# Softmax scores on quarters of the array, constants loaded behind the first units, and the conv half of the output projection as four blocks between the x sums

## The chip, the cores and the metric

One Trainium2 chip, all 8 cores. Each core takes 64 of the 512 tokens as its own rows and computes what it needs of the others itself, so the cores never exchange data. The time is device microseconds of the slowest core, the median over runs.

## The reference, cut to what matters

```python
xn = rms_norm(h_res, attn_norm_w[l])
proj = jnp.einsum('bsd,de->bse', xn, w_in[l])          # q, k, v, gate_b, gate_c, hc
q = rope(rms_norm(q, q_norm_w[l]), cos, sin)            # 8 heads x 2 halves x 64
k = rope(rms_norm(k, k_norm_w[l]), cos, sin)
sc = jnp.where(mask, einsum('bqhcd,bkhcd->bhcqk', qi, k) * scale, -1e30)
p = softmax(sc); a = p[:, :, 0] - lam * p[:, :, 1]      # two softmaxes a head
attn = rms_norm(einsum('bhqk,bkhd->bqhd', a, v), subln_w[l]) * (1.0 - lam_init)
conv = gate_b * causal_depthwise_conv(gate_c * hc, conv_w[l])
h_res = h_res + einsum('bse,ed->bsd', concatenate([attn, conv]), w_out[l])
fn = rms_norm(h_res, ffn_norm_w[l])
h_res = h_res + einsum('bsf,fd->bsd', silu(fn @ w_gate) * (fn @ w_up), w_down[l])
```

D_MODEL is 2048, d_ff 5632, all in float32.

## The kernel before

**Units.** All weights and the two layouts of x stream through SBUF as 204 units of 1 MB (128 x 2048 floats). `ORDER` lists them: T and K (x turned, and the key weights), Q, C, H, B (queries, conv gate c, conv input, conv gate b: two blocks of four units each), X and V (x by rows, and the value weights), O (output projection), G, U, D (the FFN). `O0.2` is the third unit of block O0. SP issues one DMA a unit, in that order.

**Places.** A unit lands in one of 31 places: 14 of a ring, and others that borrow scratch regions for a time (`PLACES`). A planner, `place_units`, fixes for every unit its place and the earlier unit whose use must be over (`FREE_FROM`). SP waits for that use in order (L457, `s_used`), so one late release holds back every later unit. `s_used` counts finished steps of TensorE; `DONE` gives each unit its count.

**TensorE's order.** It streams 16 key tiles (`key_tile`, three matmuls for each product, split in high and low parts), then the Q, C, H, B units (`unit`, L1175: 64 own tokens as columns, even tiles to PSUM rows 0-63 and odd ones to 64-127; C and H also multiply the edge tokens, `edge_unit`, L1187). `SLOTS` numbers three points in each of ten units, from H0.2 to H1.3, at which attention work is put in between (`side`): the points are ahead of the unit's first two matmuls, between its halves, and ahead of its edge part. Head h's scores stand at slot 3h, its `combine` at slot 3h + 4.

**Softmax of a head.** `scores(h)`: one matmul with K = 1 adds the mask, a second multiplies `q_diag` (the two 64-wide halves of 64 queries on a block diagonal, 128 x 128) with `k_t`. VectorE takes the maximum (`peak_of`), ScalarE the exponential with its sum (`exp`), VectorE makes `share` and from it `sel`, an identity scaled by 1/sum and by -lam/sum, and `combine(h)` multiplies probs with `sel` in four matmuls, which transposes and subtracts at once; VectorE writes `a_t` (`a_out`). ScalarE works in program order, so `copy_bottom("C1")` and `edge_out("C1")` stand between exp(4) and exp(5) and hold back what follows them until C1.3 is done.

**Values.** v is never formed: `x_tile(k)` makes the x sums z = x^T a for 128 columns of D (12 matmuls), and `v_pair(p)` multiplies two of them with a V unit. `PAIR_STEPS` alternates them: X0, X1, V0, X2, V1, ... with X p for two tiles. Then come the O blocks: all conv halves first (O0.0, O0.1, O1.0, ...), the attention's normalisation beside them, then the attention halves, then the FFN.

Of the kernel before, what the change touches and what calls it, by code (L numbers as in the profile page):

```python
# [47 lines left out]
PACK_A = KEEP_AT + 1  # L48
# [9 lines left out]
X_PART = "X0 V0 X1 V1 V2 X2 V3 V4 X3 V5 V6 V7"  # L58
AFTER_X = [f"O{b}.{2 * half + m}" for half in range(2) for b in range(DB) for m in range(2)]
# [11 lines left out]
for _name in BEFORE_X:  # L71
    _n += 1
    DONE[_name] = _n
PAIR_STEPS = []
for _p in range(PAIRS + 1):
    if _p < PAIRS:
        PAIR_STEPS.append(("X", _p))
    if _p > 0:
        PAIR_STEPS.append(("V", _p - 1))
for _kind, _p in PAIR_STEPS:  # L80
    if _kind == "V" or _p % 2 == 1:
        _n += 1
        DONE[f"V{_p}" if _kind == "V" else f"X{_p // 2}"] = _n
# [4 lines left out]
BLOCKS = ["Q0", "Q1", "C0", "H0", "C1", "H1", "B0", "B1"] + [f"O{b}" for b in range(DB)]  # L88
# [4 lines left out]
def last_of(b):  # L93
    return f"{b}.{(FT if b[0] == 'D' else KT) // UK - 1}"
# [7 lines left out]
BANK.update({f"O{b}": 2 + b for b in range(DB)})  # L102
BANK.update({b: n % 6 for n, b in enumerate(BLOCKS[NTH["G0"]:])})
# [24 lines left out]
def place_units():  # L128
# [5 lines left out]
    for kind, p in PAIR_STEPS:  # L134
        wants, took = ([f"V{p}"], 1.9) if kind == "V" else ([f"X{p // 2}"], 5.4)
# [40 lines left out]
SCORE_AT = {SLOTS[3 * h]: h for h in range(HEADS)}  # L176
COMBINE_AT = {SLOTS[3 * h + 4]: h for h in range(HEADS)}
# [33 lines left out]
def build(nc, x_turned, x_rows, x_own, w_k, w_v, w_in, w_out, w_gate, w_up, w_down, pack_a, pack_b, mask_row, out):  # L211
# [44 lines left out]
    q_diag = at("q_diag", qq + 8 * K, [P, HEADS, P])  # L256
# [5 lines left out]
    v_bottom = at("v_bottom", cv, [OWN, 2, NB])  # L262
# [18 lines left out]
    resid = at("resid", res, [OWN, D])  # L281
    staged = at("staged", res, [P, PACK_B])
    mask = at("mask", res + 4 * K, [1, SEQ])
    ones_row = at("ones_row", res + 6 * K, [1, P])
# [8 lines left out]
    ident2 = col("ident2", [P, OWN])  # L293
    sel = col("sel", [P, 2, OWN])
    mask_r = col("mask_r", [1, SEQ], F32R)
    ones_r = col("ones_r", [1, P], F32R)
# [76 lines left out]
    s_zero = sem("q_diag_zeroed")  # L373
# [6 lines left out]
    s_qd = sem("q_diag_ready")  # L380
# [30 lines left out]
    s_orstd = sem("attn_rstd_made")  # L411
# [14 lines left out]
    SOURCE = {"O": w_out, "G": w_gate, "U": w_up, "D": w_down}  # L426
# [22 lines left out]
    with block:  # L449

        @block.sync
        def _(sp):
            def load(u):
# [4 lines left out]
                if PLACES[n][0] == "res" and TURN[u] == 1:  # L458

                    sp.wait_ge(s_tables, 3)  # L460
                    sp.wait_ge(s_lam, 2)
                    sp.wait_ge(s_mask, 1)
                    sp.wait_ge(s_ones_r, 1)
# [21 lines left out]
            for u in range(2, UNITS):  # L485
                load(u)
# [15 lines left out]
        def _(pool):  # L502
# [25 lines left out]
            pool.wait_ge(s_used, DONE["Q0.3"])  # L528
            pool.memset(q_diag[:, :, :], 0.0).then_inc(s_zero, 1)
# [22 lines left out]
            pool.wait_ge(s_oms, 2)  # L552
            pool.tensor_tensor(o_ssq[0:OWN, :], o_ssq[0:OWN, :], half_power[0:OWN, 0:HEADS], ALU.pow).then_inc(s_orstd, 1)
# [6 lines left out]
        def _(act):  # L560
            act.dma_start(cols[:, :], pack_a).then_inc(s_cols, 16)
            act.dma_start(staged[:, :], pack_b).then_inc(s_staged, 16)
            act.dma_start(mask[:, :], mask_row).then_inc(s_staged, 16)
# [815 lines left out]
```

## Time and profile before

| | |
|---|---|
| Time, median of 3 runs | 722.03 us (721.74 to 723.16) |
| The profiled execution: its own time, its span | 724.6 us, 723.0 us |
| Spans of the 8 cores | 709.5 to 723.0 us, core 0 the longest |
| Busy in the span: PE, DVE, ACT | 573.4 us (79%), 152.2 us (21%), 122.3 us (17%) |
| Moved by DMA | 215.99 MB, mean 299 GB/s |

All rows are of core 0. PE is TensorE's matmuls, DVE is VectorE, ACT is ScalarE, POOL is GpSimd, SPq is the queue of SP that issues the DMAs. Matmul instructions of float32 appear twice in the counts (x8 is four matmuls). A busy share over the whole span hides that the stages have different limits, so the views are read by stage.

### The profile page before, as it was taken

The page shows a single profiled execution, that of the slowest core. Times are in us where ns is not written, and L with a number is a line of the kernel's source. Part 1 is how long each engine was busy: PE and PEld are TensorE (multiplying, and loading weights), DVE is VectorE, ACT ScalarE, POOL GpSimd, SP SyncE. Part 2 cuts the span into 40 slices and gives each one's busy share as a digit, 9 for nine tenths or more (in the row PEclk, how much of TensorE's full clock was granted, in tenths as well). Part 3 has the DMA queues.
Part 4 walks back from the last instruction along what each step waited for, and adds up shares of the span by engine and source line. Part 5 has one row for each costly group of instructions (what it writes and reads, how often), then busy time and mean ns, then how long its engine had stood idle before and what let it go on. Part 6 is the DMA issues. An engine that isn't in the chain of part 4 may idle for free.

```text
span 723.0 us, 7353 instructions; the slowest of 8 cores (709.5 to 723.0 us)
## 1 busy us (share of the span) xinstructions
PE 573.4 (79%) x2654; PEld 267.4 (37%) x2654; DVE 152.2 (21%) x271; ACT 122.3 (17%) x190; POOL 26.7 (4%) x33
## 2 busy tenths in 40 slices
PE   1999999999899999999996656665666665566665
PEld 1888885233333888533322212221212121111111
DVE  2644427823332310222111000010101000000000
ACT  2533323241220431112111010000101000000000
POOL 2000000600102000000000000000000000000000
PEclk9888889899997999999889999999999999999999
DMA  7798954995069959999999999999999999999993
GB/s 198 264 325 283 330 203 144 333 338 176 0 218 330 326 189 319 326 344 348 344 346 334 340 347 346 339 342 341 343 343 344 340 339 341 349 339 338 345 341 119
DMA packets 30389, 215.99 MB, mean 299 GB/s; under 512 B 3537, under 2 KB 3537, under 8 KB 4434
## 3 DMA queue, kind: packets, MB, share of 16 engines
q1 hardware_dynamic: 29984, 214.45, 87.3%
q10 hardware_dynamic: 370, 1.08, 0.6%
q8 instruction: 22, 0.36, 0.2%
q14 instruction: 13, 0.11, 0.1%
HBM read 214.99 MB, written 0.52 MB: 298 GB/s over the span
## 4 chain that ended last, share of the span: by engine, by line
SPq 48%; PE 37%; DMA 6%; DVE 4%; issue 3%; ACT 1%; DVEq 0%; ACTq 0%
SPq L478 48%; PE bank L1049 13%; PE bank L1175 10%; DMA w_raw<-in_w_down 5%; PE bank L1239 2%; PE bank L1254 2%; PE bank L1240 2%; PE bank L1241 2%; PE bank L1187 2%; DMA w_raw<-in_w_k 2%; PE bank L1119 1%; PE bank L1111 1%; DVE rot_a L797 1%; DVE k_ssq L790 1%; PE bank L1144 1%
## 5 line engine op out<-in xcount | busy, mean ns | idle before, releaser
L1175 PE MATMUL bank<-w_raw,fn 128*64 128x512 f32 x704 | 171.6, 616 | 72.8 <-DMA w_raw<-in_w_up 37.5
L1175 PE MATMUL bank<-w_raw,hid 128*64 128x512 f32 x352 | 86.5, 611 | 50.5 <-DMA w_raw<-in_w_down 50.5
L1175 PEld LDWEIGHTS bank<-w_raw,fn 128*64 128x64 f32 x704 | 51.8, 139 | 183.6 <-issue 183.5
L602 ACT ACTIVATE bottom<-bank 64x512 f32<-64x512 f32 x38 | 22.6, 595 | 375.9 <-PE bank L1175 355.6
L1175 PE MATMUL bank<-w_raw,own 128*64 128x512 f32 x256 | 69.0, 666 | 0.0
L1175 PEld LDWEIGHTS bank<-w_raw,hid 128*64 128x64 f32 x352 | 25.5, 138 | 110.8 <-issue 110.7
L1049 PE MATMUL bank<-wh,xh 128*128 128x512 f32 x128 | 54.9, 440 | 14.6 <-ACT wh L571 14.6
L1049 PE MATMUL bank<-w_lo,xh 128*128 128x512 f32 x128 | 54.0, 431 | 0.0
L1049 PE MATMUL bank<-wh,w_lo 128*128 128x512 f32 x128 | 53.2, 424 | 0.0
L1049 PEld LDWEIGHTS bank<-wh,xh 128*128 128x128 f32 x128 | 28.2, 221 | 20.3 <-issue 14.5
L1006 DVE TENSOR_TENSOR resid<-bank,resid 64x512 f32<-64x512 f32 x8 | 5.5, 683 | 141.8 <-PE bank L1175 141.8
L1175 PE MATMUL bank<-w_raw,mix 128*64 128x512 f32 x128 | 31.3, 643 | 1.2 <-DVE mix L1000 1.2
L804 DVE TENSOR_TENSOR u_nat<-bank,bottom 64x512 f32<-64x512 f32 x11 | 7.5, 683 | 116.0 <-ACT bottom L602 116.0
L1049 PEld LDWEIGHTS bank<-w_lo,xh 128*128 128x128 f32 x128 | 27.9, 218 | 5.9
L1175 PEld LDWEIGHTS bank<-w_raw,own 128*64 128x64 f32 x256 | 17.0, 147 | 35.2 <-issue 34.5
L759 DVE TENSOR_TENSOR w_lo<-w_raw,wh 128x1024 fp32r<-128x1024 f32 x16 | 19.6, 1226 | 49.1 <-ACT wh L571 49.1
L804 DVE TENSOR_TENSOR g_nat<-bank,bottom 64x512 f32<-64x512 f32 x11 | 7.5, 683 | 104.2 <-ACT bottom L602 104.2
L1049 PEld LDWEIGHTS bank<-wh,w_lo 128*128 128x128 f32 x128 | 27.1, 212 | 5.5
L1239 PE MATMUL bank<-a_hi,rows_hi 128*128 128x512 f32 x64 | 26.0, 406 | 0.0
L1240 PE MATMUL bank<-a_lo,rows_hi 128*128 128x512 f32 x64 | 25.1, 393 | 0.0
L1241 PE MATMUL bank<-a_hi,w_lo 128*128 128x512 f32 x64 | 25.0, 391 | 0.0
L569 ACT ACTIVATE xh<-w_raw,cols 128x512 fp32r<-128x512 f32 x16 | 11.6, 723 | 49.3 <-PE bank L1049 48.8
(142 smaller groups left out, 408.5 us busy)
## 6 DMA issues: line engine op xcount, KB each, us to landing
w_raw<-in_w_gate SPq DMA_DIRECT2D x44, 1024.0 KB, 32.8
w_raw<-in_w_up SPq DMA_DIRECT2D x44, 1024.0 KB, 34.4
w_raw<-in_w_down SPq DMA_DIRECT2D x44, 1024.0 KB, 34.0
w_raw<-in_w_in SPq DMA_DIRECT2D x32, 1024.0 KB, 12.4
w_raw<-in_w_out SPq DMA_DIRECT2D x16, 1024.0 KB, 13.1
w_raw<-in_w_v SPq DMA_DIRECT2D x8, 1024.0 KB, 15.5
w_raw<-in_w_k SPq DMA_DIRECT2D x7, 1024.0 KB, 13.0
w_raw<-in_x_rows SPq DMA_DIRECT2D x4, 1024.0 KB, 10.3
```

Of the source, the lines that this page charges most:

```text
L478: sp.dma_start(dst, src).then_inc(s_raw[n], 16)
L569: act.activation(xh[k % 3][:, :], turned_x(k), ACT.Copy, scale=norm_col(k)).then_inc(s_xhi, 1)
L602: act.activation(bottom[:, n % 2, :], bank[OWN:P, BANK[b], :], ACT.Copy).then_inc(s_bottom, 1)
L759: dve.tensor_tensor(key_w(k, w_lo), key_w(k), wh[k % 3][:, :].bitcast(F32), ALU.subtract).then_inc(s_wlo, 1)
L804: dve.tensor_tensor(dst, bank[0:OWN, BANK[b], :], bottom[:, NTH[b] % 2, :], ALU.add).then_inc(s_evac, 1)
L1049: return pe.matmul(bank[:, n, :], xs[:, t * P:(t + 1) * P], w[:, b * NB:(b + 1) * NB], start=k == 0 and j == 0, stop=last)
L1175: ins = pe.matmul(bank[rows, BANK[b], :], operand[:, k, 0:OWN], w[:, kk * NB:(kk + 1) * NB], start=k < 2, stop=k >= tiles - 2)
L1187: ins = pe.matmul(bank[kk * EDGE:(kk + 1) * EDGE, EDGE_BANK[b[0]], :], own[:, k, OWN:OWN + EDGE], w[:, kk * NB:(kk + 1) * NB], start=k < U ...
L1239: pe.matmul(dst, rows_hi[m % 2][:, t, d], a_hi[:, t, :, :], start=t == 0, stop=False)
L1240: pe.matmul(dst, rows_hi[m % 2][:, t, d], a_lo[:, t, :, :], start=False, stop=False)
L1241: ins = pe.matmul(dst, lo_rows[:, t, d], a_hi[:, t, :, :], start=False, stop=t == ST - 1)
L1254: ins = pe.matmul(bank[rows, V_BANKS[h // 4], c:c + DV], z[(2 * p + kk) % 4][:, h, :], w[:, (kk * HEADS + h) * DV:(kk * HEADS + h + 1) * D ...
```

## The change

Softmax works on pairs of heads. `scores(p)` is four matmuls of 64 x 64 weights, one for each head of the pair and each half, each on its own quarter of the array, reading `q_t` and `k_t` from partitions 0-63 or 64-127 and writing rows 0-63 or 64-127 of two banks. The mask, now a 128 x 512 tile, is added by VectorE into `scored`, and maximum and exponential read that. The two halves are mixed by two VectorE operations into `mixed`, which four transposes turn (`probs_turn`). Scores of pair p stand at slot 6p, its turn at 6p + 7. `q_diag`, its memset on POOL, `sel` and `ident2` are gone.

The constants (`pack_b`, and the mask as a broadcast) are issued by SP behind T1 instead of by ACT at the start; `pack_a` has rows of 512 bytes; ACT's first table load is called for by a small activation of its own; the lambda steps stand three key tiles later.

The conv half of the output projection becomes blocks P0 to P3 of two units, issued by TensorE behind V1, V2, V4, V5 and V7 (`CONV_BEHIND`), each added into `resid` on its own; the O blocks keep the attention half. `resid` moves to the conv scratch and is loaded during the x sums; the place `res` stays a place for longer. The attention's rsqrt is a root on ScalarE and a reciprocal on VectorE, and no longer POOL's power.

```diff
-X_PART = "X0 V0 X1 V1 V2 X2 V3 V4 X3 V5 V6 V7"
-AFTER_X = [f"O{b}.{2 * half + m}" for half in range(2) for b in range(DB) for m in range(2)]
+X_PART = "X0 V0 X1 V1 P0.0 V2 P0.1 X2 V3 V4 P1.0 X3 V5 P1.1 V6 V7 P2.0 P2.1 P3.0 P3.1"
+AFTER_X = [f"O{b}.{m}" for b in range(DB) for m in range(2)]
+CONV_BEHIND = {1: ["P0.0"], 2: ["P0.1"], 4: ["P1.0"], 5: ["P1.1"], 7: ["P2.0", "P2.1", "P3.0", "P3.1"]}
...
-SCORE_AT = {SLOTS[3 * h]: h for h in range(HEADS)}
-COMBINE_AT = {SLOTS[3 * h + 4]: h for h in range(HEADS)}
+HP = HEADS // 2
+SCORE_AT = {SLOTS[6 * p]: p for p in range(HP)}
+PROBS_TURN_AT = {SLOTS[6 * p + 7]: p for p in range(HP)}
...
             for u in range(2, UNITS):
+                if ORDER[u] == "K2":
+                    sp.dma_start(staged[:, :], pack_b).then_inc(s_staged, 16)
+                    sp.dma_start(mask[:, :], mask_row[0, :].partition_broadcast(P)).then_inc(s_staged, 16)
                 load(u)
...
             act.dma_start(cols[:, :], pack_a).then_inc(s_cols, 16)
-            act.dma_start(staged[:, :], pack_b).then_inc(s_staged, 16)
-            act.dma_start(mask[:, :], mask_row).then_inc(s_staged, 16)
+            act.wait_ge(s_onecol, 1)
+            act.activation(total[:, :], ones_col[:, :], ACT.Copy).then_inc(s_warm, 1)
...
-            for c in range(2):
-                half = slice(c * DK, (c + 1) * DK)
-                act.activation(q_diag[half, :, c * OWN:(c + 1) * OWN], src[half, :, :], ACT.Copy).then_inc(s_qd, 1)
+            act.activation(q_t[:, :, :], src, ACT.Copy).then_inc(s_qt, 1)
...
+            def peak_of(p, e):
+                n = 2 * p + e
+                dve.wait_ge(s_scores, p + 1)
+                if p > 0:
+                    dve.wait_ge(s_exp, n - 1)
+                dve.tensor_tensor(scored[:, e, :], bank[:, SCORE_BANKS[e], :], mask[:, :], ALU.add).then_inc(s_scored, 1)
+                dve.wait_ge(s_scored, n + 1)
+                dve.tensor_reduce(peak[:, e:e + 1], scored[:, e, :], AX.X, ALU.max).then_inc(s_peak, 1)
+                dve.wait_ge(s_peak, 2 * n + 1)
                 dve.tensor_scalar(neg_peak[:, e:e + 1], peak[:, e:e + 1], -SCALE, None, ALU.mult).then_inc(s_peak, 1)
+            def combine(p):
+                dve.wait_ge(s_exp, 2 * p + 2)
+                dve.reciprocal(share[:, :], total[:, :]).then_inc(s_share, 1)
...
+                dve.tensor_scalar(probs[:, 1, :], probs[:, 1, :], share[:, 1:2], None, ALU.mult).then_inc(s_weighed, 1)
...
+                dve.scalar_tensor_tensor(out=mixed[:, :], in0=probs[:, 0, :], scalar=share[:, 0:1], in1=probs[:, 1, :],
+                                         op0=ALU.mult, op1=ALU.add).then_inc(s_comb, 1)
...
+            for p in range(HP):
+                peak_of(p, 0)
+                peak_of(p, 1)
+                if p > 0:
+                    a_out(p - 1)
+                combine(p)
+                if p == 0:
...
                     gate(0)
+                if p == 1:
                     gated_out(0)
+                if p == 2:
                     add_bottom(wide[0][:, :], "C1")
                     a_rest(0)
...
+                for hh in range(2):
+                    for c in range(2):
+                        dims = slice(c * DK, (c + 1) * DK)
+                        ins = pe.matmul(bank[hh * OWN:(hh + 1) * OWN, SCORE_BANKS[c], :], q_t[dims, 2 * p + hh, :],
+                                        k_t[dims, 2 * p + hh, :], start=True, stop=True)
+                ins.then_inc(s_scores, 1)
+            def probs_turn(p):
+                pe.wait_ge(s_comb, p + 1)
+                if p > 0:
+                    pe.wait_ge(s_at, p)
                 for t in range(ST):
+                    ins = pe.transpose(bank[:, COMB_BANK, t * P:(t + 1) * P], mixed[:, t * P:(t + 1) * P], ident[:, :])
+                ins.then_inc(s_aturn, 1)
...
+                    b, m = p.split(".")
+                    if m == "0":
+                        if b == "P0":
+                            pe.wait_ge(s_mixc, 2)
+                        elif b == "P3":
+                            pe.wait_ge(s_zout, KT)
+                        else:
+                            pe.wait_ge(s_evac, NTH[b])
+                    unit(p, mix, CT).then_inc(s_used, 1)
```

**TensorE, from the first scores on (`_56` is H0.2, `_43` H0.3).** Before:

```order
L1110 MATMUL bank<-mask_r,ones_r 128x512 [waits w_raw_loaded13,mask_rounded,ones_rounded,q_diag_ready,k_t_ready]
L1111 MATMUL bank<-k_t,q_diag 128x512
L1175 MATMUL bank<-w_raw_56,own 64x512 x4
L1187 MATMUL bank<-w_raw_56,own 32x512 x4
L1110 MATMUL bank<-mask_r,ones_r 128x512 [waits w_raw_loaded0]
L1111 MATMUL bank<-k_t,q_diag 128x512
L1175 MATMUL bank<-w_raw_43,own 64x512 x2
L1126 MATMUL bank<-ident,spread 128x2 [waits edge_factor_spread,k_t_ready]
L1119 MATMUL bank<-sel,probs 128x64 [waits sel_made]
L1119 MATMUL bank<-sel,probs 128x64 x3
```

After, from H0.2's matmuls on; the four score matmuls of pair 0 (L1129) stand right ahead of the first row (`_44` is C1.0):

```order
L1193 MATMUL bank<-w_raw_56,own 64x512 x4
L1205 MATMUL bank<-w_raw_56,own 32x512 x4
L1193 MATMUL bank<-w_raw_43,own 64x512 [waits w_raw_loaded0]
L1193 MATMUL bank<-w_raw_43,own 64x512
L1144 MATMUL bank<-ident,spread 128x2 [waits edge_factor_spread,k_t_ready]
L1193 MATMUL bank<-w_raw_43,own 64x512 x2
L1205 MATMUL bank<-w_raw_43,own 32x512 x4
L1129 MATMUL bank<-k_t,q_t 64x512 [waits block_taken_out,edge_rows_copied,w_raw_loaded1,scores_masked]
L1129 MATMUL bank<-k_t,q_t 64x512 x3
L1193 MATMUL bank<-w_raw_44,own 64x512 x2
L1138 MATMUL bank<-ident,mixed 128x128 [waits probs_combined]
L1138 MATMUL bank<-ident,mixed 128x128 x3
```

Between scores and the work that needs their softmax there stood one unit and a third (four slots); for a pair there stand two and a third now (seven slots), with the next pair's scores among them.

**ScalarE, around C1's copies (`bottom` and `edge` of C1).** Before:

```order
L620 ACTIVATE probs,total<-bank,neg_peak 128x512 [waits peak_steps,probs_combined] x3
L602 ACTIVATE bottom<-bank 64x512 [waits units_used,block_taken_out]
L609 ACTIVATE edge_136<-bank 128x512 [waits gated_turned]
L626 ACTIVATE a_hi<-a_t 128x4x256 [waits a_t_ready]
L620 ACTIVATE probs,total<-bank,neg_peak 128x512 [waits peak_steps,probs_combined] x3
```

After:

```order
L616 ACTIVATE probs,total<-scored,neg_peak 128x512 [waits peak_steps,probs_combined] x2
L596 ACTIVATE bottom<-bank 64x512 [waits units_used,block_taken_out]
L603 ACTIVATE edge_138<-bank 128x512 [waits gated_turned]
L616 ACTIVATE probs,total<-scored,neg_peak 128x512 [waits peak_steps,probs_combined] x2
L622 ACTIVATE a_hi<-a_t 128x4x256 [waits a_t_ready]
```

Three exponentials stood behind the copies, and the rounding `a_hi` ahead of them; the four of pairs 2 and 3 stand behind them now, with `a_hi` between the pairs.

**SP's queue, units 54 to 60 (the numbers name places).** Before, V6, V7, O0.0, O0.1, O1.0, O1.1, O2.0:

```order
L478 DMA w_raw_51<-in_w_v 128x2048 [waits units_used]
L478 DMA w_raw_52<-in_w_v 128x2048 [waits units_used]
L478 DMA w_raw_53<-in_w_out 128x2048 [waits units_used]
L478 DMA w_raw_54<-in_w_out 128x2048 [waits units_used]
L478 DMA w_raw_55<-in_w_out 128x2048 [waits units_used]
L478 DMA w_raw_67<-in_w_out 128x2048 [waits units_used]
L478 DMA w_raw_56<-in_w_out 128x2048 [waits units_used]
```

After, P1.0, X3, V5, P1.1, V6, V7, P2.0:

```order
L477 DMA w_raw_51<-in_w_out 128x2048 [waits units_used]
L477 DMA w_raw_52<-in_x_rows 128x2048 [waits units_used]
L477 DMA w_raw_65<-in_w_v 128x2048 [waits units_used]
L477 DMA w_raw_53<-in_w_out 128x2048 [waits units_used]
L477 DMA w_raw_54<-in_w_v 128x2048 [waits units_used]
L477 DMA w_raw_67<-in_w_v 128x2048 [waits units_used]
L477 DMA w_raw_68<-in_w_out 128x2048 [waits units_used]
```

Before, unit 59 (O1.1) goes to the place that V1 held. In the changed order unit 56 (V5) goes to the place `res` (w_raw_65), which X0 held, and V1's place is next asked for by unit 59 again, which is V7.

## Rows read from the trace of the kernel before

**Rows 1.** Windows by stage: time, each engine's busy us, PEclk, DMA share, GB/s
```profile
14.50:115.00 100.50, 100.45 (x384) 83.15 (x384) 47.05 (x75) 36.17 (x53) 2.70 (x3) 0.85 0.79 265
157.00:213.00 56.00, 53.77 (x270) 20.18 (x270) 18.41 (x56) 10.85 (x22) 3.29 (x5) 0.97 0.41 147
235.00:300.00 65.00, 65.00 (x474) 51.47 (x474) 9.99 (x9) 18.88 (x22) 0.00 (x0) 0.99 0.86 289
340.00:711.00 371.00, 247.65 (x1046) 76.15 (x1042) 27.30 (x39) 28.34 (x48) 0.00 (x0) 0.99 0.99 342
```
**Rows 2.** Timeline of SP's queue: start us, us, and what it issues
```profile
225.52 3.76 SPq L478 DMA_DIRECT2D w_raw<-in_w_out  x3
257.11 0.80 SPq L478 DMA_DIRECT2D w_raw<-in_w_out  x2
```
**Rows 3.** Timeline of TensorE, start and length in us: V0, V1, the O blocks
```profile
247.49 1.97 PE L1254 MATMUL bank<-w_raw,z 128*64 128x128 f32 x32
255.05 1.97 PE L1254 MATMUL bank<-w_raw,z 128*64 128x128 f32 x32
296.40 16.65 PE L1175 MATMUL bank<-w_raw,mix 128*64 128x512 f32 x64
```
**Rows 4.** Window of the DMA's last gap, columns as in rows 1
```profile
252.00:260.00 8.00, 8.00 (x59) 6.53 (x58) 0.50 (x2) 1.38 (x2) 0.00 (x0) 1.00 0.10 27
```
**Rows 5.** Timeline of TensorE over the softmax; in brackets idle time before, and releaser
```profile
148.47 0.66 PE L1091 MATMUL bank<-ident,rot_a 128*128 128x128 f32 x4
...
157.16 0.46 PE L1110 MATMUL bank<-mask_r,ones_r 1*128 1x512 f32 x1 [0.62 <-ACT q_diag L657]
...
160.48 1.07 PE L1187 MATMUL bank<-w_raw,own 128*32 128x512 f32 x8
161.47 0.50 PE L1110 MATMUL bank<-mask_r,ones_r 1*128 1x512 f32 x1
161.90 1.12 PE L1111 MATMUL bank<-k_t,q_diag 128*128 128x512 f32 x2
162.96 1.08 PE L1175 MATMUL bank<-w_raw,own 128*64 128x512 f32 x4
...
164.21 1.08 PE L1119 MATMUL bank<-sel,probs 128*128 128x64 f32 x8
165.22 1.08 PE L1175 MATMUL bank<-w_raw,own 128*64 128x512 f32 x4
...
184.49 1.98 PE L1175 MATMUL bank<-w_raw,own 128*64 128x512 f32 x4
...
197.83 1.08 PE L1119 MATMUL bank<-sel,probs 128*128 128x64 f32 x8 [2.07 <-DVE sel L824]
...
213.28 1.94 PE L1175 MATMUL bank<-w_raw,own 128*64 128x512 f32 x8
```
**Rows 6.** Groups by line: shapes, count, busy us, mean ns, idle before
```profile
L790 DVE TENSOR_REDUCE k_ssq<-k_sq 128x8 f32<-128x512 f32 x8 | 5.4, 678 | 8.9 <-ACT k_sq L595 8.9
L966 DVE TENSOR_SCALAR wide<-wide,x_rstd 64x512 f32<-64x512 f32 x2 | 1.0, 478 | 0.2
L843 DVE SCALAR_TENSOR_TENSOR wide<-wide,x_r,wide 64x512 f32<-64x512 f32 x2 | 1.5, 742 | 0.2
L818 DVE RECIPROCAL share<-total 128x1 f32<-128x1 f32 x8 | 1.3, 160 | 4.4 <-ACT probs L620 4.4
L602 ACT ACTIVATE bottom<-bank 64x512 f32<-64x512 f32 x38 | 22.6, 595 | 375.9 <-PE bank L1175 355.6 <-PE bank L1187 20.3
L620 ACT ACTIVATE probs<-bank,neg_peak 128x512 f32<-128x512 f32 x8 | 5.5, 688 | 24.1 <-DVE neg_peak L813 24.1
```
**Rows 7.** Timeline of the start, columns as in rows 5
```profile
9.31 1.28 ACT L569 ACT_TABLE_LOAD   x1 [9.31 <-DMA cols<-in_pack_a]
13.35 1.06 ACT L571 ACTIVATE wh<-w_raw 128x1024 fp32r<-128x1024 f32 x1 [2.03 <-DMA w_raw<-in_w_k]
13.84 2.50 POOL L516 TENSOR_TENSOR rope_k<-staged 128x256 f32<-128x256 f32 x2 [11.63 <-DMA mask<-in_mask_row]
14.55 3.75 PE L1049 MATMUL bank<-wh,xh 128*128 128x512 f32 x8 [14.55 <-ACT wh L571]
```

More of the change, by code:

```diff
@@ L47 @@
 KEEP_AT = SUBLN_AT + 1
-PACK_A = KEEP_AT + 1
+PACK_A = P
+assert KEEP_AT < PACK_A
 CS_AT, QKW_AT, LAM_AT = 0, 2 * ST * DK, 2 * ST * DK + 4 * DK
@@ L86 @@
     DONE[_name] = _n
-BLOCKS = ["Q0", "Q1", "C0", "H0", "C1", "H1", "B0", "B1"] + [f"O{b}" for b in range(DB)]
+BLOCKS = ["Q0", "Q1", "C0", "H0", "C1", "H1", "B0", "B1"] + [f"{w}{b}" for w in "PO" for b in range(DB)]
 BLOCKS += [f"{w}{j}" for j in range(FB) for w in "GU"] + [f"D{b}" for b in range(DB)]
@@ L255, in build @@
     q_b = at("q_b", qq + 4 * K, [OWN, WIDTH])
-    q_diag = at("q_diag", qq + 8 * K, [P, HEADS, P])
+    scored = at("scored", qq + 4 * K, [P, 2, NB])
+    q_t = at("q_t", qq + 8 * K, [P, HEADS, OWN])
+    mixed = at("mixed", qq + 10 * K, [P, NB])
     q_sq = at("q_sq", qq + 12 * K, [OWN, WIDTH])
@@ L292, in build @@
     ident = col("ident", [P, P])
[L293 to L296, printed above, removed]
+    mask = col("mask", [P, SEQ])
     rope_k = col("rope_k", [P, 2, ST, DK])
@@ L983, in _, with add_resid @@
             gate_conv(1)
-            rows_rest(3)
+            def add_resid(b, step):
+                part = resid[:, int(b[1:]) * NB:(int(b[1:]) + 1) * NB]
+                dve.wait_ge(s_used, DONE[last_of(b)])
+                if step > 0:
+                    dve.wait_ge(s_evac, NTH[b])
+                dve.tensor_tensor(part, bank[0:OWN, BANK[b], :], part, ALU.add).then_inc(s_res, 1)
+                dve.wait_ge(s_res, step + 1)
+                dve.wait_ge(s_bottom, NTH[b] + 1)
+                dve.tensor_tensor(part, bottom[:, NTH[b] % 2, :], part, ALU.add).then_inc(s_evac, 1)
+            for kind, p in PAIR_STEPS:
+                if kind == "X" and p == 3:
+                    rows_rest(3)
+                    dve.wait_ge(s_resid, 16)
+                elif kind == "P" and p in (last_of("P0"), last_of("P1")):
+                    add_resid(p[:2], int(p[1]))
             heads = o_nat[:, :].rearrange("p (a h) -> p a h", a=2)
@@ L1163, in side, with unit @@
                     gated_turn(GATED_TURN_AT[at_step])
-            def unit(name, operand, tiles):
+            def unit(name, operand, tiles, skip=0):
                 b, m = name.split(".")
```

241 lines of the change are left out of this document (98 added, 143 removed).

## The prediction

> **What bounds the kernel now.** I read the busy shares by stage first, then SP's queue, then TensorE's timeline. Two stretches have different limits. From 340 to 711 us the DMA is 99% busy at 342 GB/s while TensorE works 248 of 371 us [rows 1]: the FFN runs as fast as its weights land, and a 1.05 MB unit takes 1.05 / 342 = 3.07 us. From 14.5 to 300 us it is the other way round. TensorE is busy throughout (53.8 of 56 us in the softmax, all of 65 us in the x sums [rows 1]), and the DMA waits, since no place for a unit comes free before TensorE has used it. In the softmax its share is 0.41 [rows 1].
>
> So the end is set where the DMA stops waiting for the last time. SP issues three units at 225.5 to 229.3 us and then nothing until 257.11 us [rows 2]: the next unit, O1.1, has its place from V1, which ends at 257.0 us (255.05 + 1.97) [rows 3]. The units in flight run out at 252 us, and the share falls to 0.10 [rows 4]. Behind that wait only small gaps remain; 145 units follow from there, nearly all at the DMA's own pace. Whatever lets TensorE reach V1 earlier brings forward the last landing by the same time. What TensorE saves behind that point is worth nothing, as its 123 us of idle time in the FFN show (371 - 248).
>
> **Softmax, what goes.** The stretch from the first scores (157.16 us) to the end of H1.3 (213.28) takes 56.1 us [rows 5]. A head's scores take 1.49 us (161.47 to 162.96), its combine 1.01 (164.21 to 165.22), and once TensorE waits 2.07 us for `sel` [rows 5]. Over eight heads: 8 x 1.49 + 8 x 1.01 + 2.07 = 22.1 us. The rest (ten units, the edge factor, the first turn of the gated rows, and a stretch after it in which a half of 1.0 us takes 1.9, so at 1.2 instead of 2.4 GHz [rows 5]) stays.
>
> **Softmax, what comes.** Four matmuls on quarters have no row. The nearest is the edge part, where four matmuls of 32 columns side by side take 0.99 us (160.48 to 161.47); one alone at full size takes 1.06 (161.90 to 162.96) [rows 5]. The bounds are 1.0, if all four run together, and 4.2, if none do. I take 1.05, as they too lie on separate parts of the array. The Trainium skill (TensorEngine Tiling (Array Packing), Tiling Modes) counts 64 x 64 as four tiles that work independently; by that the price would be one matmul's, and no row here shows the split by rows. Four transposes of 128 x 128 take 0.66 us [rows 5]. Together 4 x (1.05 + 0.66) = 6.8 us.
>
> **Softmax, the new waits.** VectorE has more to do for a pair: twice an addition and a maximum of 0.68 us, then a reciprocal of 0.16, a weighing of 0.48 and a mixing of 0.74 [rows 6], with some 0.1 us between dependent steps. From scores to turn that is about 6.8 us with the exponentials, against 8 us or more of matmuls in between, so pairs 0 and 1 are covered. Pairs 2 and 3 are not. The exponentials of pair 2 stand on ScalarE behind the copies of C1, which can't start before C1.3 ends. From there: two copies of 0.6, two exponentials of 0.69 with 0.2 for their sums, VectorE's 2.0, 0.25 to wake TensorE: 5.3 us [rows 6]. TensorE needs 2.1 us to get there (scores of pair 3, one half of H1.0). It waits 3.2 us, and everything behind the turn on its queue with it. Before, exp(5) stood in the same place, which is the 2.07 us above. Pair 3: VectorE is held by pair 2, then C1's addition (0.7) and `a_lo` (1.2, twice the columns of the 0.68 row [rows 6]), to 6.9 us; additions and maxima (3.3), an exponential (0.9), mixing (2.0) and the wake-up end at 13.4; TensorE is there at 12.0. Another 1.4 us. The stretch so gets 6.8 + 4.6 = 11.4 us in place of 22.1: **10.7 us less**. Bounds on the waits alone: 0, if ScalarE and VectorE are quicker than the rows, and 8.
>
> **Ahead of the softmax.** One `q_t` copy takes the place of two to `q_diag`, and the scores waited 0.62 us for the second [rows 5]: **0.6 us less**.
>
> **The start.** TensorE begins at 14.55 us, behind `wh`, which waits for the first 0.5 MB of key weights until 13.35 [rows 7]. The 0.5 MB of `pack_b` have landed by 13.84, when POOL starts on them [rows 7], so they shared the wires. At 342 GB/s [rows 1] they are 1.5 us, and key tiles run without a pause from there: **1.5 us less**. Bounds: 0, if the first landing is latency and not bytes; 3.3, if the weights come early enough that ScalarE is the limit, which without the 1.28 us table load would be free at 13.35 - 2.03 - 1.28 = 10.04 [rows 7]. The constants are wanted five key tiles in, so the later issue costs nothing; were that cover gone, the loss would be their 1.5 us and that of the wider mask (0.26 MB, 0.8 us).
>
> **X sums and P units.** TensorE's work is only reordered: four P units (eight units took 16.65 us, so some 2 us each [rows 3]) stand between the sums, four behind V7. In SP's queue the long wait moves from O1.1 (unit 59, behind V1) to V5 (unit 56, behind X0). X0 ends as V0 starts, at 247.5 [rows 3], so unit 56 goes out 9.6 us ahead of where 59 went; three units are 9.2 us. The gap is the same size within 1 us. Unit 59 is now V7, again behind V1, at 257.0, when the three have just landed. The next doubtful one is G0.2, which needs V7's use: V7 ends four P units later than 296.4, at some 304; from 257 on there are 15 units to land, 46 us, to 303. A gap of 1 to 3 us. I set this whole part at **0**, between 1 better and 3 worse. The attention's normalisation has only four P units (8 us) as cover, where eight half blocks were (16.65 [rows 3]); TensorE will wait some 3 us ahead of O0.0, and nothing hangs on it, as 15 units are on their way.
>
> **Sum.** 10.7 + 0.6 + 1.5 = 12.8 us. The profiled execution took 724.6 us by its own time, which gives 711.8; it lies 2.6 above the median of the runs shown (722.03), which gives 709.2.
>
> **Rivals.**
> *The quarters don't run together.* If only pairs do, scores cost 2.1: 4.2 us more, 1.1 of which come out of the wait of pair 2, so 9.7 saved and 712. If none do (4.2), 12.6 more, 3.1 out of the wait: 3.3 saved, 719. For it: no row shows a split by rows. Against: the split by columns costs nothing. 15 in 100.
> *The waits are shorter and the start gains all it can.* Without the two waits and with 3.3 at the start: 12.8 + 4.6 + 1.8 = 19.2 saved, 703. For it: before, with more steps, TensorE waited once. Against: the order on ScalarE. 14 in 100.
> *The DMA has a larger gap* at V7 or G0.2, or the start gains nothing: 3 to 5 worse, 713. 13 in 100.
> *TensorE's clock falls, and the time ends above 722.* In the key tiles the clock granted is 0.85, in the softmax 0.97, in the x sums 0.99 [rows 1]. With small matmuls and waits gone from the softmax, and full units among the x sums, the stretch from 157 to 300 us could look like the key tiles. 143 us at 0.85 instead of 0.98 would cost 143 x (0.98 / 0.85 - 1) = 22 us, and the time would be 731. It decides from a clock of 0.90 down (143 x (0.98 / 0.90 - 1) = 12.7). Against: the x sums are as dense as the key tiles and have their 0.99. The Trainium skill (TensorE: Matmul & The Clock Gate, Part 1: The HAM clock gate) says that dense matmuls on several cores of a die hold it to 13/16 of the clock; by that rule the trace agrees in the key tiles and not in the x sums. 5 in 100.
>
> **How the numbers follow.** The forecast, 707 to 712, has 53 in 100; it and the rivals make 100. The predicted time is its 709. To hold 8 in 10 the range takes in most of the first three rivals: 702 to 717, with the serial quarters (719) and the clock left out. A change under 0.2% (1.4 us) can't be told from none here: it would need the clock rival at its turning point, or quarters and start both at their worst: 2 in 100. Slower 5, faster 93.
>
> **What would show it.** First key matmul at about 13 us. Four score matmuls starting together, with 1.0 us to the unit behind them. 45 us from first scores to the end of H1.3, two waits of TensorE before turns 2 and 3, of 3.2 and 1.4 us, and none before turns 0 and 1. SP idle until X0 ends, near 234 us, and only one short gap behind it. 342 GB/s in the FFN as before. Wrong it would be if the scores start one after another, if the granted clock is under 0.9 from 155 to 290 us, or if the DMA's share falls for over 5 us behind 250.

## The result, and the profile after

The changed kernel takes 704.43 us (median of 4 runs, 700.88 to 706.82). Against the kernel before, run beside it, the ratio is 0.971 (95% interval 0.967 to 0.975), which on 722.03 is 701.3 us; that median of before leaves out a fourth run, of 745.39 us. So the change saved 20.7 us by the ratio and 17.6 by the two medians, where the prediction had 12.8, and the ratio puts the time just under the predicted range (702 to 717). The two profiled executions took 724.6 and 703.03 us, with spans of 723.0 (core 0) and 701.4 us (core 5).

In some executions of any of these kernels some pairs of cores show a mean granted clock near 0.945 where the others show 0.98, often with a longer span, so the ratios are taken over the fast executions alone, and beside each stands a *clear* median, over the runs in which every core's mean is above 0.965.

By stage, in windows of the changed kernel's profile (key tiles, first scores to the end of H1.3, FFN; columns as in [rows 1], which they answer):

```profile
14.50:115.00 100.50, 100.50 (x400) 81.54 (x401) 48.53 (x80) 35.73 (x51) 1.84 (x3) 0.89 0.81 266
152.77:196.00 43.23, 40.09 (x236) 11.14 (x232) 24.79 (x52) 10.79 (x22) 3.30 (x5) 0.96 0.50 176
320.00:690.00 370.00, 255.14 (x1052) 78.97 (x1052) 27.44 (x40) 28.30 (x48) 0.00 (x0) 0.96 0.99 340
```

The FFN runs at 340 GB/s as it did at 342. The softmax is 43.2 us long instead of 56.1, and the DMA is still idle for half of it. The key tiles show a granted clock of 0.89, where core 0 before had 0.85.

The start, ScalarE and TensorE (answers to [rows 7]): the first key matmul is at 13.21 us instead of 14.55, and no table load stands ahead of `wh`.

```profile
9.30 0.72 ACT L568 ACTIVATE xh<-w_raw,cols 128x512 fp32r<-128x512 f32 x1 [6.23 <-DMA cols<-in_pack_a]
12.02 1.06 ACT L570 ACTIVATE wh<-w_raw 128x1024 fp32r<-128x1024 f32 x1 [1.99 <-DMA w_raw<-in_w_k]
```
```profile
13.21 3.75 PE L1065 MATMUL bank<-wh,xh 128*128 128x512 f32 x8 [13.21 <-ACT wh L570]
```

TensorE over the softmax (answers to [rows 5]):

```profile
152.77 1.09 PE L1129 MATMUL bank<-k_t,q_t 64*64 64x512 f32 x8
153.79 1.94 PE L1193 MATMUL bank<-w_raw,own 128*64 128x512 f32 x8
...
162.01 0.66 PE L1138 MATMUL bank<-ident,mixed 128*128 128x128 f32 x4
162.60 1.08 PE L1193 MATMUL bank<-w_raw,own 128*64 128x512 f32 x4
...
182.42 0.75 PE L1138 MATMUL bank<-ident,mixed 128*128 128x128 f32 x4 [3.11 <-DVE mixed L830]
183.10 1.97 PE L1193 MATMUL bank<-w_raw,own 128*64 128x512 f32 x4
185.01 1.63 PE L1205 MATMUL bank<-w_raw,own 128*32 128x512 f32 x8
...
190.54 0.63 PE L1138 MATMUL bank<-ident,mixed 128*128 128x128 f32 x4
...
198.91 0.43 PE L1157 MATMUL bank<-ident,wide 64*128 64x64 f32 x4 [1.01 <-DVE wide L851]
```

The last row is the second turn of the gated rows, which is used below to mark the end of this stretch. Four score matmuls leave 1.02 us to the unit behind them (152.77 to 153.79), four transposes 0.59. TensorE waits 3.11 us at the turn of pair 2 and hardly at that of pair 3; behind the first of these a half unit takes 1.97 us, so it runs at 1.2 GHz for a moment. The groups that the waits were made from (VectorE and ScalarE, answers to [rows 6]) cost what the rows of before gave:

```profile
L616 ACT ACTIVATE probs<-scored,neg_peak 128x512 f32<-128x512 f32 x8 | 5.7, 717 | 9.3 <-DVE neg_peak L817 9.3
L813 DVE TENSOR_TENSOR scored<-bank,mask 128x512 f32<-128x512 f32 x8 | 5.5, 688 | 7.1 <-PE bank L1129 7.1
L815 DVE TENSOR_REDUCE peak<-scored 128x1 f32<-128x512 f32 x8 | 5.5, 686 | 0.8
L830 DVE SCALAR_TENSOR_TENSOR mixed<-probs,share 128x512 f32<-128x512 f32 x4 | 3.0, 752 | 0.6 <-DVE probs L826 0.5
```

SP's queue, V0, and the window around the last gap (answers to [rows 2], [rows 3], [rows 4]):

```profile
203.17 0.33 SPq L477 DMA_DIRECT2D w_raw<-in_x_rows  x1
227.41 0.33 SPq L477 DMA_DIRECT2D w_raw<-in_w_v  x1
```
```profile
227.66 1.97 PE L1272 MATMUL bank<-w_raw,z 128*64 128x128 f32 x32
```
```profile
222.00:230.00 8.00, 8.00 (x60) 6.51 (x59) 0.13 (x1) 3.17 (x3) 0.00 (x0) 0.94 0.81 283
```

SP is idle until X0 ends, as predicted, and V0 starts at 227.66 us, 19.8 us ahead of core 0 before. From V0 to the end of the span it is 473.7 us; before it was 475.5. So nearly all of the 21.6 us lies ahead of V0, and the question is why that part gave more than 12.8.

### The profile page after: what moved, and what is told of

It is laid out like the page before. It is cut to its first block, busy times and chain, and to the rows that moved or that the text cites. A ratio compares the mean times of both kernels' runs of the same rounds, so it can differ in the third digit from the quotient of the medians.

```text
span 701.4 us, 7289 instructions; the slowest of 8 cores (691.2 to 701.4 us)
## 1 busy us (share of the span) xinstructions
PE 559.1 (80%) x2614; PEld 257.2 (37%) x2614; DVE 162.8 (23%) x273; ACT 125.3 (18%) x196; POOL 22.7 (3%) x31
## 4 chain that ended last, share of the span: by engine, by line
SPq 41%; PE 39%; DMA 11%; DVE 4%; issue 3%; ACT 1%; DVEq 0%; ACTq 0%
SPq L477 41%; PE bank L1065 13%; PE bank L1193 12%; DMA w_raw<-in_w_gate 5%; DMA w_raw<-in_w_down 5%; PE bank L1257 2%; PE bank L1258 2%; PE bank L1272 2%; PE bank L1259 2%; PE bank L1205 2%; DMA w_raw<-in_w_k 1%; DVE rot_a L798 1%; DVE k_ssq L791 1%; PE bank L1162 1%; PE bank L1107 1%
## 5 line engine op out<-in xcount | busy, mean ns | idle before, releaser
L1193 PE MATMUL bank<-w_raw,fn 128*64 128x512 f32 x704 | 173.8, 626 | 69.2 <-DMA w_raw<-in_w_up 37.0
L1193 PE MATMUL bank<-w_raw,hid 128*64 128x512 f32 x352 | 88.2, 622 | 45.4 <-DMA w_raw<-in_w_down 45.2
L596 ACT ACTIVATE bottom<-bank 64x512 f32<-64x512 f32 x42 | 24.9, 594 | 368.4 <-PE bank L1193 346.6
L1193 PE MATMUL bank<-w_raw,own 128*64 128x512 f32 x256 | 65.2, 638 | 0.0
L994 DVE TENSOR_TENSOR resid<-bank,resid 64x512 f32<-64x512 f32 x12 | 8.2, 682 | 164.6 <-PE bank L1193 164.6
L1065 PEld LDWEIGHTS bank<-wh,xh 128*128 128x128 f32 x128 | 27.4, 215 | 18.9 <-issue 13.2
## 6 DMA issues: line engine op xcount, KB each, us to landing
w_raw<-in_x_rows SPq DMA_DIRECT2D x4, 1024.0 KB, 15.9
```

The lines of the kernel that those rows point to most:

```text
L596: act.activation(bottom[:, n % 2, :], bank[OWN:P, BANK[b], :], ACT.Copy).then_inc(s_bottom, 1)
L1065: return pe.matmul(bank[:, n, :], xs[:, t * P:(t + 1) * P], w[:, b * NB:(b + 1) * NB], start=k == 0 and j == 0, stop=last)
L1193: ins = pe.matmul(bank[rows, BANK[b], :], operand[:, skip + k, 0:OWN], w[:, kk * NB:(kk + 1) * NB], start=k < 2, stop=k >= tiles - 2)
```

## The experiments

Twelve kernels, four on each of three chips (called chips 1 to 3 here), each beside runs of the kernel before on the same chip. The clear medians of before agree across the three (715.1, 715.3, 714.1), and so do those of the changed kernel (695.4, 694.6).

| kernel | median us, all runs | ratio to before, 95% | clear median us (runs) |
|---|---|---|---|
| before, chips 1, 2, 3 | 717.42, 715.45, 718.5 | | 715.1 (6), 715.3 (10), 714.1 (7) |
| changed again, chip 1 | 695.46 | 0.972 (0.968 to 0.976) | 695.4 (5) |
| changed again, chip 3 | 694.45 | 0.967 (0.962 to 0.973) | 694.6 (5) |
| constants first, chip 1 | 698.12 | 0.977 (0.972 to 0.982) | 697.5 (3) |
| conv units last, chip 1 | 698.41 | 0.974 (0.969 to 0.979) | 698.1 (1) |
| the same, own banks, chip 3 | 694.5 | 0.967 (0.962 to 0.973) | 694.5 (4) |
| softmax alone, chip 2 | 700.49 | 0.979 (0.977 to 0.981) | 699.4 (1) |
| before, no wait for `sel`, chip 3 | 711.72 | 0.995 (0.991 to 0.999) | 711.2 (8) |
| turns later, chip 1 | 698.86 | 0.977 (0.972 to 0.981) | none |
| places, chip 2 | 694.64 | 0.970 (0.968 to 0.973) | 694.3 (5) |
| turns later and places, chip 2 | 695.95 | 0.972 (0.967 to 0.976) | 690.2 (3) |

**Both kernels again.** No edit.

> The changed kernel, nothing edited: how far one execution lies from the next, and whether the granted clock that the first profile showed belongs to the change. If the change raised the clock (first profile: 0.89 and 0.94 in the key tiles on the two dies, where before they had 0.85 and 0.91), the key tiles show that again, on both dies. If the higher clock was the chance of one execution, one die or both fall back to about 0.85, the spans of the cores differ from the first profile's by up to 8 us in the key tiles, and the median of the runs comes out 2 to 5 us above 703.

> The changed kernel, nothing edited, beside the runs of this call: 0.971 to 0.973 of the time before. In the softmax the cores that show 1.2 GHz behind the turn of pair 2 have no wait at the turn of pair 3, and those that don't show it wait about 1.6 us there, so that the stretch from first scores to second gated turn is 46.1 us in both; one further slow stretch anywhere else makes it 47.7.

> The kernel before, nothing edited: its profile where the granted clock is as high as in the second profile of the changed kernel (0.98 to 0.99 over the span). If the extra gain is the change's own, the stretch from the first scores to the second turn of the gated rows stays near 59 to 60 us at that clock too (46.1 after), the DMA still has 5 us or more of idle time between 235 and 290 (0 to 1.4 us after), and the spans lie 17 us above those of the changed kernel. If it was the clock of two unequal executions, that stretch comes out near 57, and the spans within 13 us.

The last is one run, 715.62 us, its slowest core 714.1; the profiled run of the changed kernel on chip 1 is 695.47, slowest 693.9. The key tiles of core 0, first before, then changed (columns as in [rows 1]):

```profile
14.50:101.00 86.50, 86.50 (x380) 71.58 (x379) 45.15 (x73) 34.84 (x51) 0.56 (x1) 1.00 0.89 299
```
```profile
14.50:101.00 86.50, 86.50 (x373) 71.37 (x373) 43.38 (x71) 34.96 (x49) 1.85 (x3) 1.00 0.93 308
```

Both have the full clock there, so the 0.85 against 0.89 of the first pair of profiles was no part of the change; neither branch of the first expectation had foreseen that. These two executions compare at equal clocks, if on different chips. Between 235 and 290 us the DMA of the kernel before is idle for 2 to 7 us, by core, where 5 or more was expected. The ratio on chip 3, 0.967, is below the 0.971 to 0.973 expected, but they lie within its interval. As means over the eight cores: first key matmul 13.9 us before, 12.6 after; first scores 147.3 and 145.15; from there to the second turn of the gated rows 60.9 and 46.5; from there to V0 28.2 and 27.4; from V0 to the end 472.0 and 471.4. The gain is 2.15 + 14.4 + 0.8 + 0.6 = 17.9 us. In the first pair of profiles the second term is the same (61.0 and 46.5). The slowest core gains 20.2, as in these two executions it lay 5.8 us above the mean before and 3.5 after.

**The parts apart.** *Constants first:*

```diff
-                if ORDER[u] == "K2":
-                    sp.dma_start(staged[:, :], pack_b) ...
+            act.dma_start(staged[:, :], pack_b) ...     # behind cols, with the mask
```

> The changed kernel with the rope tables and the mask issued first again, by ScalarE's queue, as before; all else as changed (ScalarE's table is still loaded early). If the start is worth what the prediction took (1.5 us) and no more, the first key matmul stands near 14 us instead of 12.5, and the time rises by 1 to 2 us, to about 705. If more of the unexpected 8 us comes from the start (the key tiles after it run quicker too, the clock granted in them with them), the time rises by 4 us or more, and the key tiles show a lower clock or pauses. If the end does not follow the start at all, no difference.

It is 2.1 us slower by the clear medians, 2.7 by the others, so the start is worth somewhat more than 1.5. The first key matmul moved from 12.6 to 15.8 us as a mean over the cores. On core 0 `wh` starts at 14.30 us, behind a wait for the weights:

```profile
14.30 1.06 ACT L569 ACTIVATE wh<-w_raw 128x1024 fp32r<-128x1024 f32 x1 [4.96 <-DMA w_raw<-in_w_k]
```

where the unedited kernel has it at 12.50 with 2.76. The table load is done by then in both, so it is the constants' transfers that delay the weights. (Here they are 0.79 MB, as the mask is the wide one; between before and after the first matmul moved by 1.3 us, near the predicted 1.5.)

*Conv units last:*

```diff
-X_PART = "X0 V0 X1 V1 P0.0 V2 P0.1 X2 V3 V4 P1.0 X3 V5 P1.1 V6 V7 P2.0 P2.1 P3.0 P3.1"
+X_PART = "X0 V0 X1 V1 V2 X2 V3 V4 X3 V5 V6 V7 P0.0 P0.1 P1.0 P1.1 P2.0 P2.1 P3.0 P3.1"
```

> The changed kernel with all eight conv units of the output projection behind V7: the sums over x and the values stand in their old order, and the unit behind the long wait of SP is a conv unit. Theory A (the extra gain was made by TensorE ahead of the first value unit: shorter waits, a higher clock) expects no difference, within 1.5 us, as the same unit number waits for the same end of X0. Theory B (the extra gain is the new order, the term that the prediction set at nothing) expects 5 us or more to be given back, about 709, with a gap of the DMA of over 5 us between 225 and 245.

The same edit puts all eight P units into `CONV_BEHIND[7]`. By the median of six runs it is 3 us slower, between the two theories; but two of the six (706.87 and 731.48) lie far above the rest, the middle of the other four is 696.9 us, 1.5 above the changed kernel, and the intervals of the two ratios overlap. Its trace names a cost of the edit's own: three of the blocks share a bank, so two of them waited 1.9 us each for the one ahead to be added, which the old O blocks never did. With a bank for each (`BANK.update({"P0": 5, "P1": 4, "P2": 3, "P3": 2})`, and without those waits):

> All conv units behind V7 as in the earlier run, but each of the four blocks in a bank of its own, so that no block waits for the one before it to be taken out (in the earlier run two waits of 1.9 us and the DMA idle for 2.4 to 3.6 us between 260 and 290). If those waits made the earlier run's loss of some 3 us, none of it is left: the order of the units is worth nothing, as the prediction had it. If the order itself is worth what the prediction missed, it stays 2 to 3 us slower than the changed kernel, and the DMA is idle for 2 us or more behind 240.

694.5 against 694.45 us: nothing is left. The order of the units is worth nothing that these runs can tell, and the loss was the edit's own.

*Softmax alone* (both edits, banks shared; the early table load and the moved `resid` stay as changed):

> The changed kernel with the constants issued first and all conv units behind V7: of the change only the softmax on quarters (and what moved with it in memory) is left. If the parts add, it gives back what the two did apart, 2.7 and 1 to 3 us, and stands at about 700 where the changed kernel has 695.5 and the one before 717: the softmax alone is worth 13 us or more, against 11.3 in the prediction. If the softmax is worth 11.3 and the rest comes of the parts together, about 705 or more.

It is 15.0 us faster than before (700.49 against 715.45), although by the runs above its two edits cost 4 to 6 us, which the changed kernel doesn't pay. In its trace the first key matmul comes 2.0 us later than before (15.9 us as a mean), and the stretch from first scores to second gated turn is 46.9 us in place of 60.9. So the surplus sits in the softmax.

**What the softmax gives beyond the sum.** In the sixteen cores of the two later profiles of the changed kernel the rows read in one of two ways. Core 5 of the one on chip 1, and then core 6 of the same execution, from the turn of pair 2 to that of pair 3:

```profile
175.18 0.63 PE L1138 MATMUL bank<-ident,mixed 128*128 128x128 f32 x4 [3.08 <-DVE mixed L830]
175.74 1.97 PE L1193 MATMUL bank<-w_raw,own 128*64 128x512 f32 x4
177.64 1.79 PE L1205 MATMUL bank<-w_raw,own 128*32 128x512 f32 x8
...
183.33 0.63 PE L1138 MATMUL bank<-ident,mixed 128*128 128x128 f32 x4
```
```profile
176.06 0.63 PE L1138 MATMUL bank<-ident,mixed 128*128 128x128 f32 x4 [3.08 <-DVE mixed L830]
176.62 1.08 PE L1193 MATMUL bank<-w_raw,own 128*64 128x512 f32 x4
...
184.21 0.63 PE L1138 MATMUL bank<-ident,mixed 128*128 128x128 f32 x4 [1.65 <-DVE mixed L830]
```

Core 5 runs some three microseconds at 1.2 GHz behind the wait and loses 1.6 us, and then finds the second `mixed` ready. Core 6 keeps 2.4 GHz and waits 1.65 us for it. The two turns lie 8.15 us apart in both: the slow stretch is paid out of the wait. Core 6 had its slow stretch earlier, behind the first turn of the gated rows, where nothing covers it: first scores to second gated turn is 47.7 us there and 46.1 in core 5. Six cores of that execution have the one, two the other; on chip 3 it is four and four. In the first profile of the changed kernel core 2 has no slow stretch at all: it waits 3.08 and 1.65 us, and takes 46.1 us too.

The kernel before had no such cover. Core 2 of its second profile, around the wait for `sel`:

```profile
188.32 1.94 PE L1119 MATMUL bank<-sel,probs 128*128 128x64 f32 x8 [2.06 <-DVE sel L824]
190.19 1.98 PE L1175 MATMUL bank<-w_raw,own 128*64 128x512 f32 x4
192.10 1.94 PE L1187 MATMUL bank<-w_raw,own 128*32 128x512 f32 x8
...
194.68 2.07 PE L1111 MATMUL bank<-k_t,q_diag 128*128 128x512 f32 x2
```

Others had theirs behind the first turn of the gated rows, without a wait ahead of it, and some of them longer; core 6 of the same profile:

```profile
173.55 1.97 PE L1119 MATMUL bank<-sel,probs 128*128 128x64 f32 x8
...
181.95 1.98 PE L1175 MATMUL bank<-w_raw,own 128*64 128x512 f32 x4
183.85 1.10 PE L1119 MATMUL bank<-sel,probs 128*128 128x64 f32 x8
```

Each core before lost 1.5 us or more to stretches at 1.2 GHz, core 2 6.3. Without any, scores to gated turn would take 57.6 us (core 0: 59.1 less the 1.5 behind the wait for `sel`); the mean is 60.9, so they cost 3.3 us a core, and 46.5 - 46.1 = 0.4 after (0.8 on chip 3). The cover is only part of that. Each core of the changed kernel still loses 1.4 to 1.6 us to a slow stretch, so of the 2.9 us between 3.3 and 0.4 some 1.8 are that less is lost, and some 1.2 that in six cores of eight the wait covers it. To see if the wait brings the slow stretch, head 5's combine was put two slots later in the kernel before:

```diff
-COMBINE_AT = {SLOTS[3 * h + 4]: h for h in range(HEADS)}
+COMBINE_AT = {SLOTS[3 * h + 4 + (2 if h == 5 else 0)]: h for h in range(HEADS)}
```

> The kernel before with the combine of head 5 two slots later, behind the next half unit and edge, so that TensorE no longer waits 2.06 us for its weights; nothing else. If a wait is followed by a stretch at 1.2 GHz and that stretch is part of what the change took away, first scores to second gated turn falls by 2.06 and by 1.5 more, from 58.7 to about 55 us, in the cores with no other slow stretch, and the time by 3 us or more. If the slow stretch comes anyway, by 2 us, to 56.6.

The wait fell to 0.2 us (and 0.3 at the next combine), and the time by 2.9 us by the clear medians. Cores 1 and 2 show no slow stretch at all, and 55.4 us by the first `q_diag` matmul, 3.3 less than the 58.7 of core 0 with the wait. But the other six have one behind the first gated turn, which costs 1.6 to 4.9 us. Behind the former wait no core is slow any more, where four of eight were; yet taking the wait away does not take every slow stretch away, and the expectation holds in two cores of eight.

**Does a microsecond ahead of V0 still move the end?**

```diff
-PROBS_TURN_AT = {SLOTS[6 * p + 7]: p for p in range(HP)}
+PROBS_TURN_AT = {SLOTS[n]: p for p, n in enumerate([7, 13, 22, 28])}
-GATED_TURN_AT = {("C1.2", 0): 0, ("B0.1", 0): 1}
+GATED_TURN_AT = {("C1.2", 0): 0, ("B0.2", 0): 1}
```

> The changed kernel with the turns of pairs 2 and 3 three slots later, and the second turn of the gated rows one unit later; nothing else. The 3.1 us that TensorE waits at the turn of pair 2, and the 1.0 us at the gated rows, should go. Theory A (each microsecond of TensorE ahead of the first value unit moves the end) expects 3 to 4 us less, about 699. If the end is set by the order in which places come free behind the first value unit (theory B), or if the wait only moves to the next turn, no difference.

By its median it is slower than the changed kernel, not 3 to 4 us faster. Its trace has both answers. The sums over x in core 0 and in core 4:

```profile
215.00:240.00 25.00, 25.00 (x168) 19.18 (x169) 2.72 (x3) 7.04 (x7) 0.00 (x0) 0.81 0.83 267
```
```profile
215.00:240.00 25.00, 25.00 (x168) 18.27 (x164) 6.20 (x5) 6.88 (x8) 0.00 (x0) 1.00 1.00 333
```

Cores 4 and 5 kept their clock: V0 at 213.8 and 215.1 us against a mean of 219.0 in the unedited kernel, spans 687.0 and 685.1 against 690.5. The other six were granted 0.81 from some 197 us on, and in them the DMA ran dry for 6 to 7 us between 260 and 290 us. Of the two waits only the one at pair 2 went (0.2 us); the 1.65 us at pair 3 stayed. All six timed runs had at least one pair near 0.945.

*Places:* the two places of the old query area are not given out again until X3 is used.

```diff
-PLACES += [("qq", n, AFTER_SCORES, UNIT_OF["G1.0"]) for n in range(2)]
+PLACES += [("qq", n, AFTER_SCORES, UNIT_OF["V7"]) for n in range(2)]
+PLACES += [("qq", n, DONE["X3"], UNIT_OF["G1.0"]) for n in range(2)]
```

> The changed kernel with the two places in the old query area not given out again until the sums over x have ended, so that V7 goes to a place that B1.0 leaves free and no longer waits for V1, and G0.2 waits for X3 and not for V7. Where the granted clock is high the DMA was idle for 0 to 1.4 us behind 220 us, so theory A expects no difference there (within 1 us), and up to 4 us less in cores whose clock is lower. If the waits for V1 and V7 still set the end, 2 to 4 us less in every run. If two places fewer starve the DMA later, 2 to 5 us more.

No difference (0.970 against 0.967 and 0.972), as theory A had it.

> The later turns together with the places of the run beside this one. The later turns alone took the first value unit 3.3 us forward where the clock held (spans 685 and 687), but in other cores the clock granted in the sums over x fell to 0.81 and the DMA was idle for 6.6 us between 260 and 290, behind V7. If that idle time is the wait of G0.2 for V7, it goes here and the time is 692 or less, 3 us under the changed kernel. If the wait only moves to another place, or the lower clock itself sets the end, it stays at 698.

Where all cores kept their clock, 690.2 us, some 4 to 5 less than the changed kernel; in the three runs with a pair near 0.945 698.8 to 702.7. As a median it is no better. In its profile V0 starts at 214.6 us as a mean over the cores, 5.1 ahead of the run with the places alone on the same chip, and the mean span is 3.6 us shorter: most of what is gained ahead of V0 still reaches the end where the clock holds. Nothing is slow behind the turn of pair 2, where the wait is 0.2 us; core 0:

```profile
174.16 0.63 PE L1139 MATMUL bank<-ident,mixed 128*128 128x128 f32 x4 [0.21 <-DVE mixed L831]
174.72 1.08 PE L1194 MATMUL bank<-w_raw,own 128*64 128x512 f32 x4
```

With the later turns none of the sixteen cores of two profiles is slow there, where ten of sixteen were in the two later profiles of the unedited kernel; five keep a stretch behind the first gated turn. So in this kernel the wait of 3.1 us does bring the slow stretch behind it.

**The price of a quarter.** The second component's scores are left out, and the first one's made twice on the same rows:

```diff
-                        ... q_t[dims, 2 * p + hh, :], k_t[dims, 2 * p + hh, :], ...
+                        ... q_t[0:DK, 2 * p + hh, :], k_t[0:DK, 2 * p + hh, :], ...
```

> The changed kernel with the second component's score matmuls taking rows 0 to 63 of q_t and k_t as well, not 64 to 127: the scores of that component are left out and the first one's made twice, so the output is another. Of the four matmuls two and two now lie on the same quarters. If the quarters run together because they are separate parts of the array, the four take two matmuls' time, 1.9 to 2.1 us to the unit behind them in place of 1.02. If it is something else that makes them quick, 1.0 still.

```profile
145.45 1.94 PE L1129 MATMUL bank<-k_t,q_t 64*64 64x512 f32 x8
147.32 1.94 PE L1193 MATMUL bank<-w_raw,own 128*64 128x512 f32 x8
```

1.87 us in place of 1.02 (core 2; the one run took 700.08 us): two matmuls on one quarter follow each other, and four on four quarters run together.

## Why the prediction was wrong, step by step

- **What bounds the kernel**: right. From V0 to the end it is 472.0 us before and 471.4 after, and nearly all of the gain lies ahead of V0.
- **Scores and transposes**: 1.02 and 0.59 us for 1.05 and 0.66. The Trainium skill (TensorEngine Tiling (Array Packing), Tiling Modes) counts 64 x 64 as four tiles that work independently; the 1.02 agrees, and the 1.87 with two on a tile shows the split by rows.
- **The new waits**: 3.08 us for the predicted 3.2 at pair 2. The second was predicted at 1.4 and is 1.65 where the clock holds; where it does not, as in the first profile, the wait is absent because TensorE comes late.
- **The start and `q_t`**: 2.15 us to the first scores at equal clocks, for the predicted 2.1. With the constants issued first again, and with the wider mask, the kernel is 2.1 to 2.7 us slower.
- **Order of the P units set at 0**: right, 694.5 against 694.45 once the edit's own waits were removed. The gap that was to stay within 1 us is smaller (the share is 0.81 in the window of 222 to 230 us, for 0.10 in that of before), but taking it away altogether (places) gave nothing.
- **The step that failed** is the softmax term, 10.7 us, which measured 14.4, and in it the sentence that the stretch at 1.2 GHz behind the gated rows "stays". The work and the waits were priced well: old less new without such stretches is 57.6 - 46.1 = 11.5 us, near the 10.7. The stretches cost 3.3 us a core before and 0.4 after. Some 1.8 us of that is that they lose less in the changed kernel (1.4 to 1.6 us in each core, where it was 1.5 to 6.3), and some 1.2 us that in most cores the new wait for pair 3 absorbs them: the wait and the slow stretch were priced as if they added, and they overlap. Why less is lost stays open: with the wait for `sel` cut to 0.2 us the kernel before still loses 2.6 us a core.
- **How it was missed**: the stretch was read on core 0, which lost 1.6 us, and taken for all. The other cores of the same profile take up to 65.4 us from first scores to second gated turn, where core 0 takes 59.1; the mean is 61.0.
- **The rest of the surplus**: of the 5.1 us between 12.8 and 17.9 the softmax makes 3.7; 0.8 lie between the second gated turn and V0 and 0.6 behind V0, where the prediction had nothing.
- **A second omission**: the time is that of the slowest of eight cores, and the sum held no term for their spread. In the two profiled executions the slowest lay 5.8 us above the mean before and 3.5 after, which makes 2.3 us. As a mean over the clear runs of both kernels it is 4.5 and 3.4, with 2 to 8.5 and 1.3 to 5.6 in single runs, so about 1 us is what the runs support.
- A part of the 21.6 us of the first pair of profiles is the clock: the B units took 16.04 us on core 0 before, at a granted clock of 0.76, and 13.09 on core 5 after, at 0.93. At equal clocks that stretch hardly differs (28.2 and 27.4 us from second gated turn to V0), so it was not the change.
- **The rivals**: quarters one after another are out. The case of 703 us had the size by luck, as the waits came. The fall of the clock did not come with this change (0.96 from 155 to 290 us on core 5 of its first profile), but it came in the run with the later turns (0.81 in six cores), with about 10 us between the spans of the cores at 0.81 and the two others, where that rival had 22 us at 0.85.

Open: why a pair is granted 0.81 in one execution and not in another. Of the 12 timed runs with later turns 9 had a pair near 0.945, of 12 of the unedited kernel 2; where no wait was removed, 3 of 6 with the constants first, 5 of 6 with the conv units last, 4 of 5 with both, and of the kernel before 17 of 40. So the later turns are not shown to be the cause.

## What to carry to other kernels

A wait and a slow stretch of the clock on the same engine are not two terms: if the wait is for another engine's chain, time lost just ahead of it costs nothing as long as the wait is longer, so price the interval between two arrivals, not its parts. Read a stretch on every core before taking one core's loss for all, above all when the time is that of the slowest. And when an experiment undoes a part, look for the waits that the undoing itself adds (here a shared bank, two waits of 1.9 us) before reading its time.

## What the runs showed of the hardware

- With the same matmuls in the key tiles, from 40 to 104 us, the eight cores were granted 1.00 in every profile on chips 1 to 3. In the first pair of profiles it was 0.81 on cores 0 to 3 and 0.91 on 4 to 7 before, 0.93 to 0.94 and 0.88 after. The Trainium skill (TensorE: Matmul & The Clock Gate, Part 1: The HAM clock gate) says that a whole die goes to 13/16 of the clock once three of its cores run dense matmuls. The 0.81 of cores 0 to 3 is that fraction and came by die; the 0.81 in the x sums with later turns is it too, but came by pairs: cores 4 and 5 had 1.00 beside 6 and 7 at 0.81 in the same stretch. The 1.00 of all eight in the key tiles doesn't agree with it.
- Behind a wait of TensorE of 3.1 us ten of sixteen cores ran for some three microseconds at 1.2 GHz; with the wait cut to 0.2 us none of sixteen did there. Other stretches came without a wait ahead of them, behind a group of small matmuls (64x64 and 128x2), and cost up to 4.9 us.
- Four 64 x 64 matmuls of 512 columns on four quarters took 1.02 us, with no gap to a unit of another tile size before or behind them; two and two on the same quarters took 1.87 us.
